# Hybrid encoder layer: parameters loaded as rows, other orders of the group steps and the hand-over, and all copies of transposed probabilities on VectorE

## The chip, the cores and the metric

The kernel runs on one core of one Trainium2 chip. The metric is the device time of one launch in microseconds (us). Before the change the median of three runs is 2056.54 us (2052.14 to 2057.65).

## The reference

One encoder layer over 2048 tokens of width 1024. After an RMS-norm one projection feeds two branches; their outputs are normalised, joined and projected; a mixture of experts follows. Cut to what is computed in the stage that changes:

```python
h = rmsnorm(x, ln1)
proj = h @ w_in                      # q 512 | k 128 | v 128 | xr 512 | gr 512
attn = windowed_attention(q, k, v)   # 8 query heads, 2 key heads of 64; 16 blocks of 128
                                     # queries against 3 key blocks; RMS-norm of q and k,
                                     # relative-position bias, one sink logit for each head
xc = centred_depthwise_conv(xr)      # 4 taps
r = sigmoid(xc @ w_a + b_a); i = sigmoid(xc @ w_i + b_i)      # per direction
a = exp(-8 * r * softplus(-lam)); u = sqrt(1 - a * a) * i * xc
h_f, h_b = scan(a, u), reverse_scan(a, u)
lru = (h_f + h_b) * gelu(gr)
x = x + concat(rmsnorm(attn), rmsnorm(lru)) @ w_out
x = x + hierarchical_moe(rmsnorm(x))
```

## The kernel before

`stage_branches` holds the normalisation, the input projection and both branches. The output projection and the experts come after it and are not touched. Each engine has its own instruction stream, written out by hand; the streams meet only by semaphores, and each engine works strictly in the order in which its stream is written. That order is what the change alters.

**Start.** SyncE (SP) issues the loads in order: x tiles 0 and 1 (`load_x`), the weight rows of the recurrent branch (L389), x tiles 2 and 3, twelve element-wise loads of per-channel parameters (L396: each element of `params` is 4 bytes on another partition), the gate weights (L403), the weights of q, k and v (L407), then one 2 MB store `s_bias` (L409), which spreads the bias rows, 8 partitions of `u_t`, over 128 rows each; behind it the attention gain, the sink, four loads of the q and k gains (L414, L415), the stores of the normalised x (`store_h`, L373) and, in the first step, the next x tile. `ln1_col` (L514) comes by a DMA of GpSimd. ScalarE (ACT) and VectorE (DVE) split weights and normalised x into a high and a low part: `high_w`/`low_w` for a weight row, `square_x`, `mean_x`, `norm_x`, `high_h`/`low_h` for an x tile. The bias row is made in `set_bias_row` (L795 to L799).

**Group steps.** `branch_schedule` runs steps g = 0 to 9 over eight groups of 256 tokens. A step has up to four parts: `proj` (g < 8: TensorE projects group g into xr and gr), `front` (group m = g-1: convolution `conv` in two halves, gate products `gate(0..3)` with sigmoids, gelu, decays, tanh, square, variance), `back` (group k = g-2: square root of `u_t` on ScalarE, `u_t * xi_f` and four forward scans on VectorE) and `following` (x tiles 2g+2 and 2g+3 are normalised, stored and the next ones loaded). PSUM banks `J_ps` (projections), `S_ps` (gates, later scores) and `T_ps` (transposes) are shared.

**Hand-over.** Steps 8 and 9 have no projection: ScalarE and VectorE prepare `q_hi` and `q_lo`, finish groups 6 and 7 and scan them. `attention_schedule` then begins: tile steps t = 0 and 1 (edge -2 and -1) only project q, k and v of tiles 0 and 1 and normalise q and k; the gate products of group 7 stand among tile 0's projections on TensorE.

**Attention tiles.** Tile step t does attention for block b = t-2 and the projections of tile t. In head i of 8: scores on TensorE, `neg` (the fused add, minimum and row maximum, L943, on VectorE), exponential on ScalarE (L717), transpose on TensorE (L1130), a copy of the transposed probabilities out of PSUM (`pT_copy`), product with v (L1140). The copies of even heads are VectorE's (L918), those of odd heads ScalarE's (L667). Between the heads stand parts of the backward recurrence: odd t: decays, tanh, square (`first`) and the output of the pair before (`third`); even t: variance, square root, `u_t * xi_f`, scans, addition of `h_f` (L998), product with `gel` (L1015), called `second`. At a tile's end VectorE writes `qT` (L1024), then `sink_dif` (L1028) and the scaling of the output. Twelve tiles run in a hardware loop of pairs (odd, even).

Of the kernel before, what the change touches and what calls it, by code (L numbers as in the profile page):

```python
# [27 lines left out]
P = 128  # L28
# [75 lines left out]
def stage_branches(nc, io, scr, keep, w_lo_tail, w_out_raw, w_out_in):  # L104
# [4 lines left out]
    with ctx:  # L109
# [9 lines left out]
        LEFT, WIDE = 2, GRP + 3  # L119
        ident = sb("ident", [P, P])  # L120
        ones = sb("ones", [P, HD])
        tiny = sb("tiny", [P, 1])
        ln1_col = sb("ln1_col", [P, DC])
        attn_gain = sb("attn_gain", [P, QW])
        q_gain = sb("q_gain", [P, 1])
        q_scale = sb("q_scale", [P, 1])
        k_gain = sb("k_gain", [P, 1])
# [3 lines left out]
        params = sb("params", [P, LC, NPAR])  # L131
# [60 lines left out]
        h_b = xc  # L192
        sq = x_pad[:, :, :, :].rearrange("p a c n -> p (a c n)")[:, 0:LC * GRP].rearrange("p (c n) -> p c n", n=GRP)
# [26 lines left out]
        ln1_in = sem("ln1_in")  # L220
        consts = sem("consts")
        params_in = sem("params_in")
# [104 lines left out]
        N_CONSTS = 6  # L327
# [20 lines left out]
        def lru_work(s, edge):  # L348


            first = s.parity == 1 and edge != NT - 1
# [12 lines left out]
        def _(sp):  # L364
# [54 lines left out]
            def step(g, proj, front, back, following):  # L419
                if g == NGRP - 1:  # L420
# [32 lines left out]
            sp.dma_start(bias[:, :, :], shifted).then_inc(bias_loaded, 16)  # L453
            sp.wait_ge(rb_stored, 16 * NGRP)
# [4 lines left out]
            load_group("xi_back", xi_f, 0, xi_in)  # L459
            sp.wait_ge(hf_stored, 16 * NGRP)  # L460
# [1798 lines left out]
```

## Time and profile before

| | us |
|---|---|
| median of three runs | 2056.54 (2052.14 to 2057.65) |
| time of the profiled execution | 2055.52 |
| its span | 2053.9 |
| TensorE busy | 1784.4 (87%) |
| VectorE busy | 1124.2 (55%) |
| ScalarE busy | 1075.5 (52%) |
| GpSimd busy | 326.8 (16%) |

The stage that changes takes the first 863 us: start 0 to 101, group steps 101 to 342, hand-over 342 to 411.5 (the first `neg` of head 0), the first attention tile to 440.9, the tiles with projections to 813, the last two to 863. The output projection and the experts take the rest. In a timeline row stand start, duration, engine, line, operation, names (out<-in), shapes, count and, in brackets, how long the engine was idle before it and what released it. In a row of a table by stretches stand the stretch, its length, busy time and instruction count of TensorE, its weight loads, VectorE, ScalarE and GpSimd, then the granted TensorE clock as a share of 2.4 GHz, the DMA share and GB/s.

### The profile page before, as it was taken

The numbers are of one execution on the slowest core, as the hardware profiler recorded it, in microseconds if no ns is written. First come the engines' busy times: TensorE is split into PE (matmuls) and PEld (weight loads), VectorE is DVE, ScalarE is ACT, GpSimd is POOL, SyncE is SP. The second block draws the span as 40 slices with busy tenths as digits, with TensorE's granted clock in tenths as the row PEclk, the third lists the DMA queues.
The fourth block names the chain that finished last, engine by engine and source line by source line (L and its number), as shares of the span: only waits on it lengthen the run. The fifth ranks groups of instructions, "written<-read, shape, count | busy, mean of one in ns | idle before, by whom it ended". The sixth has DMA issues, their size and how long they took to land. (4 is left out here: it accounts for less than half of the span.)

```text
span 2053.9 us, 32517 instructions
## 1 busy us (share of the span) xinstructions
PE 1784.4 (87%) x10566; PEld 1552.0 (76%) x10567; DVE 1124.2 (55%) x1815; ACT 1075.5 (52%) x1704; POOL 326.8 (16%) x433
## 2 busy tenths in 40 slices
PE   6098996588888988699995399999999999999997
PEld 6098996477777777478884388888888888888886
DVE  4144455355665556532245376688875847546452
ACT  3155767454455555411111276688875848556462
POOL 1000000010011001010004422222222222222221
PEclk9599998799999999799997599999999999999999
DMA  7533343433232331175554688799996979857651
GB/s 209 115 140 144 140 159 119 187 121 103 102 112 92 112 123 57 62 237 192 202 191 122 201 265 285 263 363 369 363 361 198 346 229 310 276 174 250 221 169 36
DMA packets 179931, 396.26 MB, mean 193 GB/s; under 512 B 24472, under 2 KB 50488, under 8 KB 179864
## 3 DMA queue, kind: packets, MB, share of 16 engines
q1 hardware_dynamic: 162888, 352.67, 49.2%
q0 software_dynamic: 16992, 42.92, 8.5%
q8 instruction: 31, 0.51, 0.1%
q14 instruction: 20, 0.16, 0.0%
HBM read 309.49 MB, written 95.73 MB: 197 GB/s over the span
## 5 line engine op out<-in xcount | busy, mean ns | idle before, releaser
L2035 DVE TENSOR_TENSOR ring_w_lo<-ring_raw,ring_w_hi 128x1024 fp32r<-128x1024 f32 x380 | 444.6, 1218 | 120.8 <-ACT ring_w_hi L1985 120.8
L1985 ACT CAST ring_w_hi<-ring_raw 128x1024 fp32r<-128x1024 f32 x372 | 370.9, 1048 | 0.0
L2103 PE MATMUL moe_U_ps<-ring_w_hi,moe_x_hi 128*128 128x256 f32 x752 | 215.0, 286 | 0.0
L2107 PE MATMUL moe_U_ps<-ring_w_hi,moe_x_lo 128*128 128x256 f32 x752 | 211.7, 281 | 0.0
L2106 PE MATMUL moe_U_ps<-ring_w_lo,moe_x_hi 128*128 128x256 f32 x752 | 211.2, 281 | 0.0
L1094 PE MATMUL J_ps<-h_area,w_hi 128*128 128x256 f32 x512 | 154.3, 301 | 51.9 <-DVE h_area L754 51.5
L2103 PE MATMUL moe_G_ps<-ring_w_hi,moe_x_hi 128*128 128x512 f32 x376 | 149.8, 399 | 2.8 <-DVE moe_x_lo L2040 2.8
L2103 PE MATMUL moe_Y_ps<-ring_w_hi,moe_h_hi 128*128 128x512 f32 x376 | 151.8, 404 | 0.0
L717 ACT ACTIVATE att_buf<-att_buf,neg_max 128x384 f32<-128x384 f32 (+1 forms) x128 | 76.8, 600 | 139.2 <-DVE neg_max L943 138.6
L2106 PE MATMUL moe_G_ps<-ring_w_lo,moe_x_hi 128*128 128x512 f32 x376 | 149.6, 398 | 0.0
L2107 PE MATMUL moe_G_ps<-ring_w_hi,moe_x_lo 128*128 128x512 f32 x376 | 149.5, 398 | 0.0
L2107 PE MATMUL moe_Y_ps<-ring_w_hi,moe_h_lo 128*128 128x512 f32 x376 | 149.2, 397 | 0.0
L2106 PE MATMUL moe_Y_ps<-ring_w_lo,moe_h_hi 128*128 128x512 f32 x376 | 148.8, 396 | 0.0
L1095 PE MATMUL J_ps<-h_area,w_hi 128*128 128x256 f32 x512 | 147.2, 287 | 0.0
L2106 PEld LDWEIGHTS moe_U_ps<-ring_w_lo,moe_x_hi 128*128 128x128 f32 x752 | 141.6, 188 | 2.3
L2103 PEld LDWEIGHTS moe_U_ps<-ring_w_hi,moe_x_hi 128*128 128x128 f32 x752 | 141.6, 188 | 2.0
L1094 PEld LDWEIGHTS J_ps<-h_area,w_hi 128*128 128x128 f32 x512 | 100.6, 197 | 54.3 <-DVE h_area L754 52.1
L2107 PEld LDWEIGHTS moe_U_ps<-ring_w_hi,moe_x_lo 128*128 128x128 f32 x752 | 141.5, 188 | 0.0
L1994 ACT CAST moe_h_hi<-moe_H_ps 128x256 fp32r<-128x256 f32 x94 | 35.0, 373 | 182.7 <-PE moe_H_ps L2125 182.7
L943 DVE CUSTOM_DVE_ANT_0 att_buf<-S_ps,bias,neg_sink 128x384 f32<-128x384 f32 (+1 forms) x128 | 76.2, 597 | 89.5 <-PE S_ps L1210 85.6
L1210 PE MATMUL S_ps<-kT,qT 128*128 (+2 forms) x256 | 116.3, 540 | 0.5 <-issue 0.5
L1925 POOL DMA_INDIRECT out<-moe_y_row,moe_add_row x49 | 80.5, 1643 | 220.5 <-ACT moe_y_row L2018 214.4
(317 smaller groups left out, 4104.6 us busy)
## 6 DMA issues: line engine op xcount, KB each, us to landing
ring_raw<-in_w_gate SPq DMA_DIRECT2D x64, 1024.0 KB, 8.1
ring_raw<-in_w_up SPq DMA_DIRECT2D x64, 1024.0 KB, 7.6
ring_raw<-in_w_down SPq DMA_DIRECT2D x64, 1024.0 KB, 9.6
x_in<-in_x SPq DMA_DIRECT2D x16, 512.0 KB, 5.5
s_h_hi<-h_area SPq DMA_DIRECT2D x16, 512.0 KB, 2.7
s_h_lo<-h_area SPq DMA_DIRECT2D x16, 512.0 KB, 3.9
h_area<-s_h_hi SPq DMA_DIRECT2D x16, 512.0 KB, 4.9
h_area<-s_h_lo SPq DMA_DIRECT2D x16, 512.0 KB, 6.1
```

The lines of the kernel that those rows point to most:

```text
L717: nc.scalar.activation(p_buf[i % 2][:, c0:c1], s_buf[i % 2][:, c0:c1], ACT.Exp, bias=neg_max[:, i:i + 1], scale=-1.0, accum_out=exp_sum[:, ...
L943: nc.vector.tensor_tensor_reduce(out=s_buf[i % 2][:, c0:c1], in0=S_ps[i % 2][:, c0:c1], in1=bias[:, i, c0:c1], scale=1.0, scalar=neg_sink[ ...
L1094: nc.tensor.matmul(branch_ps[jj], w_hi[:, c, cols], hi, start=c == 0, stop=False)
L1095: nc.tensor.matmul(branch_ps[jj], w_hi[:, c, cols], lo, start=False, stop=False)
L1210: nc.tensor.matmul(S_ps[i % 2][:, c0:c1], qT[par][:, i, :], kT[:, bass.ds(k0 + c0, c1 - c0)], start=True, stop=True).then_inc(scores_done, 1)
L1925: nc.gpsimd.indirect_dma_start(out=out, out_offset=bass.IndirectOffsetOnAxis(ap=add_row[1][:, 2:3], axis=0), in_=y_row[:, :], in_offset=No ...
L1985: nc.scalar.copy(w_hi[:, n, :], raw[:, n, :]).then_inc(w_hi_ready, 1)
L1994: nc.scalar.copy(h_hi[:, 2 * half:2 * half + 2, :], H_ps[half]).then_inc(h_hi_ready, 1)
L2035: nc.vector.tensor_tensor(w_lo[:, n, :], raw[:, n, :], w_hi[:, n, :], ALU.subtract).then_inc(w_ready, 1)
L2103: leading = nc.tensor.matmul(out, hi, w_hi[:, slot, cols], start=first, stop=False)
L2106: nc.tensor.matmul(out, hi, w_lo[:, slot, cols], start=False, stop=False)
L2107: return nc.tensor.matmul(out, lo, w_hi[:, slot, cols], start=False, stop=last)
```

## The change

Four edits in `stage_branches`, all of them order and place; the arithmetic is the same.

1. **Parameters as rows.** The twelve element-wise loads, the four gain loads and GpSimd's `ln1_col` go. Eleven DMAs, each with whole rows of 128 elements (the gains: 64), are issued from ScalarE's queue ahead of its first square, into `par_rows`; one TensorE transpose and one VectorE copy make `par_cols` (flag `params_ready`), and `params`, `ln1_col`, `q_gain` and `k_gain` become views of it. x tile 0's high part is made before the first weight row, x tile 1's after it; the bias product on TensorE comes after the transposes of tile 1.
2. **Group steps.** The square root of group k stands ahead of `high_h(2g+2)` and the gelus on ScalarE, the product `inputs(k)` ahead of `mean_x`, `low_h(2g+2)`, `norm_x` on VectorE.
3. **Hand-over.** Steps 8 and 9 return at once. Instead the end of groups 6 and 7 is written among the projections of tiles 0 and 1 on every engine. The first attention tile (edge 0) takes the backward decays, tanh and square as well (ScalarE at heads 1, 2, 3, the root at head 5), and its part `second` stands four heads later on VectorE. The load of the shifted bias is issued ahead of this work.
4. **Copies.** `pT_copy` is VectorE's for all heads, after `neg` of the next head; that of head 7 comes after `copy_qT`, and in even tiles after the product with `gel`.

The parameters, on SyncE, ScalarE and TensorE:

```diff
-            with nc.allow_non_contiguous_dma("per-channel parameters, 24 KB"):
-                for col, name, n in ((CONV, "conv_w", 4), (CONVB, "conv_b", 1), (BA, "lru_ba", 2), (BI, "lru_bi", 2),
-                                     (LAM, "lru_lambda", 2), (GAIN, "out_norm_lru", 1)):
-                    for k in range(n):
-                        sp.dma_start(params[:, :, col + k],
-                                     io[name][k, :].rearrange("(c p) -> p c", p=P)).then_inc(params_in, 16)
...
-            for g in range(GROUPS_KV):
-                part = slice(g * HD, (g + 1) * HD)
-                sp.dma_start(q_gain[part, :], io["q_norm"].rearrange("a d -> d a")).then_inc(consts, 16)
-                sp.dma_start(k_gain[part, :], io["k_norm"].rearrange("a d -> d a")).then_inc(consts, 16)
             store_h(0)
             store_h(1)
...
+            row = 0
+            for name, n in (("conv_w", 4), ("conv_b", 1), ("lru_ba", 2), ("lru_bi", 2), ("lru_lambda", 2), ("out_norm_lru", 1)):
+                act.dma_start(par_rows[row:row + n * LC, :], io[name].rearrange("k (c p) -> (k c) p", p=P)).then_inc(rows_in, 16)
+                row += n * LC
+            act.dma_start(par_rows[row:row + DC, :], io["ln1"].rearrange("a (c p) -> (a c) p", p=P)).then_inc(rows_in, 16)
+            for i, name in enumerate(("q_norm", "k_norm")):
+                for g in range(GROUPS_KV):
+                    act.dma_start(par_rows[row + DC + i:row + DC + i + 1, g * HD:(g + 1) * HD], io[name]).then_inc(rows_in, 16)
             square_x(0)
             square_x(1)
-            act.wait_ge(ln1_in, 16)
+            high_h(0)
+            act.wait_ge(params_ready, 1)
             for c in range(DC):
                 high_w(c)
                 if c == 0:
-                    high_h(0)
-                if c == 2:
                     high_h(1)
...
             transpose_x(0)
+            pe.wait_ge(rows_in, 16 * N_ROWS_IN)
+            nc.tensor.transpose(J_ps[3][:, 0:NROWS], par_rows[:, :], ident[0:NROWS, 0:NROWS]).then_inc(rows_T, 1)
+            transpose_x(1)
             pe.wait_ge(bucket_in, 32)
             nc.tensor.matmul(S_ps[0][0:HEADS, :], table[:, :], onehot, start=True, stop=True).then_inc(bias_mm, 1)
-            transpose_x(1)
```

The hand-over on ScalarE, then on TensorE (tiles 0 and 1):

```diff
+            root(last - 1)
+            square_k(0)
+            square_q(0)
+            gate(last, 0)
+            gate(last, 1)
+            copy_kT(0)
+            square_q(1)
+            gate(last, 2)
+            square_k(1)
+            gate(last, 3)
+            gelus(last)
+            copy_kT(1)
+            forward_decays(last)
+            root(last)
...
                 if edge == -2:
+                    project_kv(0, DC)
                     gate_products(NGRP - 1, 0)
+                    project_q(0, DC)
+                    gate_products(NGRP - 1, 1)
+                    transpose_qk()
+                    return
+                if edge == -1:
+                    project_q(0, DC)
+                    gate_products(NGRP - 1, 2)
                     project_kv(0, DC)
-                    gate_products(NGRP - 1, 1)
-                    project_q(0, DC // 2)
-                    gate_products(NGRP - 1, 2)
-                    project_q(DC // 2, DC)
                     gate_products(NGRP - 1, 3)
                     transpose_qk()
```

The tile step on VectorE:

```diff
-                    if i % 2 == 1 and attn:
+                    if i >= 1:
                         pT_copy(b, i - 1, c0, c1)
...
                 if proj:
-                    if edge == -2:
-                        dve.wait_ge(qT_zeroed, 2)
-                        dve.wait_ge(gain_ready, 2)
...
+                    copy_qT(t, par)
+                for i in range(HEADS - LATE, HEADS):
+                    second_part(i)
                 if attn:
-                    wait(dve, neg_ready, 8 * b + 8)
+                    pT_copy(b, HEADS - 1, c0, c1)
                     nc.vector.tensor_tensor(sink_dif[:, :], sink[:, :], neg_max[:, :], ALU.add).then_inc(sink_dif_ready, 1)
```

In a group step, on ScalarE (`u_t<-u_t,tiny` is the square root, `h_area<-T_ps` the high part of x tile 2g+2, `x_pad<-J_ps` the copy of xr), before:

```order
L552 ACTIVATE junk,x_sum<-x_in 128x1024
L586 COPY x_pad<-J_ps 128x2x256
L561 CAST h_area<-T_ps 128x1024
L622 ACT_TABLE_LOAD
L622 ACTIVATE gel<-J_ps 128x512 x2
L627 ACT_TABLE_LOAD
L627 ACTIVATE u_t<-u_t,tiny 128x1024
L586 COPY x_pad<-J_ps 128x2x256
```

and after:

```order
L566 ACTIVATE junk,x_sum<-x_in 128x1024
L603 COPY x_pad<-J_ps 128x2x256
L617 ACT_TABLE_LOAD
L617 ACTIVATE u_t<-u_t,tiny 128x1024
L575 CAST h_area<-T_ps 128x1024
L611 ACT_TABLE_LOAD
L611 ACTIVATE gel<-J_ps 128x512 x2
L603 COPY x_pad<-J_ps 128x2x256
```

The root and its table load moved from behind the gelus to the front of the high part.

In the hand-over, on VectorE, the rows from group 7's gated inputs (`xi_f<-xi_f,xc`) to the end of tile 0's query scaling before (the rest of tile 0's q and k work and all of tile 1's follow behind them):

```order
L895 TENSOR_TENSOR xi_f<-xi_f,xc 128x1024
L898 TENSOR_TENSOR xi_b<-xi_b,xc 128x1024
L901 SCALAR_TENSOR_TENSOR u_t<-u_t,r_f 128x1024
L863 TENSOR_TENSOR u_t<-u_t,xi_f 128x1024
L871 SCALAR_TENSOR_TENSOR h_f<-a_t,carry_f,u_t 128x256 x4
L874 COPY carry_f<-h_f 128x4
L907 TENSOR_SCALAR q_scale<-q_gain 128x1
L908 TENSOR_SCALAR neg_sink<-sink 128x8
L974 TENSOR_REDUCE q_sum<-q_sq 128x8
L977 TENSOR_SCALAR q_rstd<-q_sum 128x8
L990 TENSOR_TENSOR q_row<-J_ps,q_rstd 128x2x4x64
```

and the rows of after from tile 1's key scaling to the first `neg` (`att_buf,neg_max<-...`):

```order
L999 TENSOR_TENSOR k_row<-J_ps,k_rstd 128x128
L925 TENSOR_TENSOR xi_f<-xi_f,xc 128x1024
L927 TENSOR_TENSOR xi_b<-xi_b,xc 128x1024
L1009 TENSOR_SCALAR qT<-T_ps,q_scale 64x512 x2
L906 SCALAR_TENSOR_TENSOR u_t<-u_t,r_f 128x1024
L901 TENSOR_TENSOR u_t<-u_t,xi_f 128x1024
L917 SCALAR_TENSOR_TENSOR h_f<-a_t,carry_f,u_t 128x256 x4
L920 COPY carry_f<-h_f 128x4
L1099 ISA att_buf,neg_max<-S_ps,bias,neg_sink 128x256
```

The q and k work of both tiles moved ahead of group 7's last steps; its scan now stands right before the first `neg`.

At the end of an even attention tile, on VectorE (`xc<-xc,gel` is the product with gel, `att_buf<-J_ps` a copy of probabilities), before:

```order
L943 ISA neg_max 128x1
L918 COPY att_buf<-J_ps 128x384
L1008 TENSOR_TENSOR k_row<-J_ps,k_rstd 128x128
L1015 TENSOR_TENSOR xc<-xc,gel 128x1024
L81 ISA
L1024 TENSOR_SCALAR qT<-T_ps,q_scale 64x512 x2
L1028 TENSOR_TENSOR sink_dif<-sink,neg_max 128x8
```

and after:

```order
L1099 ISA neg_max 128x1
L1046 COPY att_buf<-J_ps 128x384
L999 TENSOR_TENSOR k_row<-J_ps,k_rstd 128x128
L1089 TENSOR_TENSOR xc<-xc,gel 128x1024
L81 ISA
L1009 TENSOR_SCALAR qT<-T_ps,q_scale 64x512 x2
L1046 COPY att_buf<-J_ps 128x384
L1132 TENSOR_TENSOR sink_dif<-sink,neg_max 128x8
```

Head 7's copy, before on ScalarE beside this, now stands behind `qT` and ahead of `sink_dif`.

## Rows read from the trace of the kernel before

**Rows 1.** Table by stretches: stages, the start's stall, one end of tile.

```profile
0.00:101.00 101.00, 35.37 (x227) 31.78 (x228) 26.46 (x51) 23.66 (x35) 9.01 (x20) 0.77 0.62 160
101.00:342.00 241.00, 227.27 (x1664) 218.53 (x1664) 118.00 (x231) 149.54 (x259) 7.87 (x13) 0.97 0.40 145
342.00:411.50 69.50, 31.67 (x140) 26.24 (x140) 34.08 (x61) 39.94 (x72) 4.68 (x4) 0.72 0.43 164
...
440.90:813.00 372.10, 335.61 (x1983) 277.20 (x1981) 222.92 (x539) 193.64 (x474) 37.09 (x38) 0.93 0.30 103
...
50.00:80.00 30.00, 1.73 (x15) 1.52 (x13) 0.00 (x0) 0.00 (x0) 0.00 (x0) 0.59 0.48 54
...
608.00:614.50 6.50, 6.50 (x25) 5.51 (x24) 4.07 (x9) 3.33 (x9) 0.56 (x1) 0.51 0.63 212
```

**Rows 2.** Waits, 0 to 110 us: total, times, longest (us).

```profile
ACT junk L552 <- DMA x_in<-in_x: 66.9, 4, 53.3
...
PE J_ps L1094 <- DVE h_area L754: 51.5, 2, 49.1
```

**Rows 3.** Timeline of SP's queue, start: when each issue began and took.

```profile
19.91 2.08 SPq L396 DMA_DIRECT2D params<-in_conv_w  x4
...
36.72 0.86 SPq L409 DMA_DIRECT2D s_bias<-u_t  x1
...
56.21 4.65 SPq L411 DMA_DIRECT2D sink<-in_attn_sink  x1
60.91 4.64 SPq L414 DMA_DIRECT2D q_gain<-in_q_norm  x1
...
87.59 1.20 SPq L368 DMA_DIRECT2D x_in<-in_x  x1
```

**Rows 4.** Timeline of VectorE, start: scaling of x tile 1.

```profile
10.88 4.21 DVE L748 TENSOR_SCALAR x_in<-x_in,x_scale 128x1024 f32<-128x1024 f32 x1 [0.67 <-POOL x_scale L101]
```

**Rows 5.** Timeline of VectorE in one group step.

```profile
191.04 1.22 DVE L863 TENSOR_TENSOR u_t<-u_t,xi_f 128x1024 f32<-128x1024 f32 x1
```

**Rows 6.** Timelines of the same step, ScalarE, then TensorE.

```profile
193.79 1.06 ACT L552 ACTIVATE junk<-x_in 128x1024 bf16<-128x1024 f32 x1 [6.02 <-DMA x_in<-in_x]
...
197.24 2.50 PE L1073 MATMUL S_ps<-xc,gates 128*128 128x256 f32 x8 [3.17 <-ACT xi_f L600]
```

**Rows 7.** Timeline of TensorE in the hand-over.

```profile
357.74 3.78 PE L1073 MATMUL S_ps<-xc,gates 128*128 128x256 f32 x8 [15.96 <-DVE xc L841]
...
393.83 1.08 PE L1180 MATMUL T_ps<-ident,q_row 128*128 128x128 f32 x4 [18.29 <-DVE k_row L1008]
...
394.78 0.78 PE L1152 MATMUL J_ps<-h_area 128*128 128x512 f32 x1
...
402.77 0.28 PE L1166 MATMUL J_ps<-kv_hi,h_area 128*128 128x256 f32 x1
```

**Rows 8.** Timeline of ScalarE, hand-over: gelus of group 7, last sigmoid.

```profile
353.27 1.28 ACT L622 ACT_TABLE_LOAD   x1
354.56 1.09 ACT L622 ACTIVATE gel<-J_ps 128x512 f32<-128x512 f32 x2
...
375.95 0.47 ACT L600 ACTIVATE xi_b<-S_ps,params 128x256 f32<-128x256 f32 x1
```

**Rows 9.** Timeline of VectorE: end of group 7's scan, first neg.

```profile
388.58 0.17 DVE L874 COPY carry_f<-h_f 128x4 f32<-128x4 f32 x1
...
411.51 0.48 DVE L943 CUSTOM_DVE_ANT_0 att_buf<-S_ps,bias,neg_sink 128x256 f32<-128x256 f32 x1 [0.31 <-PE S_ps L1210]
```

**Rows 10.** Groups by line, 440.9 to 813: count | busy, mean ns | idle before.

```profile
L1130 PE MATMUL J_ps<-ident,att_buf 128*128 128x128 f32 x312 | 54.6, 286 | 30.6 <-ACT att_buf L717 18.4 <-ACT att_buf L667 12.2
...
L918 DVE COPY att_buf<-J_ps 128x384 f32<-128x384 f32 x52 | 28.8, 554 | 27.2 <-PE J_ps L1130 27.2
```

**Rows 11.** Timeline of VectorE at the end of an even tile.

```profile
607.36 1.21 DVE L1015 TENSOR_TENSOR xc<-xc,gel 128x1024 f32<-128x1024 f32 x1
608.50 1.52 DVE L1024 TENSOR_SCALAR qT<-T_ps,q_scale 64x512 f32<-64x512 f32 x2
```

More of the change, by code:

```diff
@@ L348, in lru_work @@
         def lru_work(s, edge):
-            first = s.parity == 1 and edge != NT - 1
+            first = s.parity == 1 and edge not in (-1, NT - 1)
             second = s.parity == 0 and edge != -2
@@ L512, in _ @@
             minus_half = keep["minus_half"]
-            with nc.allow_non_contiguous_dma("one gain for each input channel, 4 KB"):
-                nc.gpsimd.dma_start(ln1_col[:, :], io["ln1"].rearrange("a (c p) -> p (a c)", p=P)).then_inc(ln1_in, 16)
             nc.gpsimd.dma_start(onehot, io["bucket_onehot"]).then_inc(bucket_in, 16)
@@ new lines, in gelus, with root @@
+            def gelus(m):
+                if m:
+                    act.wait_ge(gel_stored, 16 * m)
+                for pair in range(2):
+                    act.wait_ge(branch_mm, 2 * LC * m + LC + 2 * pair + 2)
+                    nc.scalar.activation(gel[:, 2 * pair:2 * pair + 2, :],
+                                         J_ps[2 + pair][:, :].rearrange("p (c n) -> p c n", n=GRP),
+                                         ACT.Gelu_apprx_tanh).then_inc(gelu_done, 1)
+            def root(n):
+                wait(act, var_ready, n + 1)
+                nc.scalar.activation(u_t[:, :, :], u_t[:, :, :], ACT.Sqrt, bias=tiny[:, 0:1]).then_inc(root_ready, 1)
@@ L611, in step @@
                 if following:
                     square_x(2 * g + 3)
[L613 to L614 removed]
+                copy_xr(g, 0)
+                if back:
+                    root(k)
                 if following:
@@ L617, in step @@
                 if front:
[L618 to L629 removed]
+                    gelus(m)
+                copy_xr(g, 1)
                 if following and 2 * g + 4 < NT:
@@ L685, in tile_step @@
                         nc.scalar.copy(a_hi[:, :, :], T_view[:, 0:QW // P, :]).then_inc(ah_ready, 1)
-                    if i == 1 and second:
-                        wait(act, var_ready, NGRP + n + 1)
-                        nc.scalar.activation(u_t[:, :, :], u_t[:, :, :], ACT.Sqrt, bias=tiny[:, 0:1]).then_inc(root_ready, 1)
+                    if edge == 0:
+                        if i in (1, 2, 3):
+                            first_part(2 * i + 1)
+                        if i == 5:
+                            root(NGRP + n)
+                    elif i == 1 and second:
+                        root(NGRP + n)
+                    if first:
+                        first_part(i)
                     if i == 2 and third:
@@ new lines, in copy_qT @@
+            def copy_qT(t, par):
+                wait(dve, qkT_done, t + 1)
+                wait(dve, scores_done, 8 * (t - 1))
+                for g in range(GROUPS_KV):
+                    part = slice(g * HD, (g + 1) * HD)
+                    nc.vector.tensor_scalar(qT[par][part, g * QPK:(g + 1) * QPK, :], T_view[part, 0:QPK, :],
+                                            q_scale[part, 0:1], None, ALU.mult).then_inc(qT_ready, 1)
+            last = NGRP - 1
+            conv(last, 0)
@@ new lines, in _ @@
+            conv(last, 1)
+            for c in range(DC):
+                dve.wait_ge(q_hi_ready, c + 1)
+                nc.vector.scalar_tensor_tensor(q_lo[:, c, :], q_raw[:, c, :], ln1_col[:, c:c + 1],
+                                               q_hi[:, c, :], ALU.mult, ALU.subtract).then_inc(q_ready, 1)
+            sum_k(0)
+            scale_k(0)
+            inputs(last - 1)
+            sum_q(0)
+            scan_forward(last - 1)
+            scale_q(0)
+            dve.wait_ge(qT_zeroed, 2)
@@ L910, in low_a @@
+            dve.wait_ge(gain_ready, 2)
+            copy_qT(0, 0)
+            sum_q(1)
+            scale_q(1)
+            sum_k(1)
+            scale_k(1)
+            gated_inputs(last)
+            copy_qT(1, 1)
+            variance(last)
+            inputs(last)
+            scan_forward(last)
             def low_a(b):
```

475 lines of the change are left out of this document (247 added, 228 removed).

## Prediction

> **What bounds the kernel now.** I read the table by stretches first, because the change touches only the stage up to 863 us and the 87% of TensorE over the whole span says little about it. The reader is to see in [rows 1] that the group steps (101 to 342 us) and the attention tiles (440.9 to 813) keep TensorE busy for 227 of 241 and 336 of 372 us, so that there an edit can cost easily and gain little, while the start is busy for 35 of 101 us and the hand-over for 32 of 69.5. Idle TensorE is what edits 1 and 3 can take. The waits [rows 2] name the start's: one wait of 49.1 us, whose end was x tile 4 landing (ScalarE waited 53.3 us). The queue of SP [rows 3] says why the load was late: issued at 87.59. Up to 36.72 us an issue of a parameter load takes 0.52 us (four in 2.08); behind the 2 MB store `s_bias` each takes 4.65, whether it moves the sink or 64 elements of a gain. So SP isn't paying for the loads but waiting for room behind the store. In the middle of that time (50 to 80 us) the DMA share is 0.48 and the rate 54 GB/s [rows 1]: 2 MB at that rate is 39 to 41 us; ending near 82, where SP's long steps end, its data began near 41, some 4 us after its issue, behind the q, k and v weights.
>
> The DMA share is also what the Trainium skill makes of the store ("DMA: Bandwidth & Descriptors", "Why a DMA increments its semaphore by 16 and not by 1"): a transfer uses the largest number of engines, up to 16, that divides the slowest dimension of both sides, here 8. The 0.48 agrees.
>
> **Part 1, parameters as rows.** Removed: 12 issues on SP (19.91 to about 26.6, [rows 3] for the first four), four issues behind the store and one on GpSimd. Priced at their face, the four gains are 4 x 4.65 = 18.6 us ahead of the x load. I don't take that: the slots go to the stores of h, and their data and the x load's lie behind `s_bias` on the same engines in any case. What counts is when `s_bias` starts. Without 12 issues SP has the gate, q, k and v weights queued about 5.7 us earlier, but then it must wait for the masked bias row, which VectorE has today at 30.2. ScalarE now issues 11 DMAs before its first square; at 0.52 each they take 5.7 us, of which about 3.4 lie past the arrival of x tile 0. With the parameter transpose, the later bias product and the weight rows behind both x tiles, the row comes at 34.5 by my replay of the streams. So the store is issued at 34.5, not 36.72, and its data begin about 2 us later, no longer behind the weights: 36.7 instead of 41, 4.3 us earlier; 2.2 if they lag the issue as today, 5.7 if the row is there in time. I take 4.3, and 1.0 for the shorter queue behind it: **-5.3 us**, bounds -8 and -1. TensorE's first block ends some 3.6 us later by the same replay; the 49.1 us wait covers this, and without it it would be on the path.
>
> The scaling of x tile 1 took 4.21 us [rows 4], against 0.75 of its sister rows, with two GpSimd memsets under it. By the Trainium skill ("SBUF — State Buffer", "Who interferes with whom") GpSimd and VectorE share a port pair that one holds for a whole instruction; the trace agrees. By that rule x tile 1 keeps its 4.2 us wherever its scaling meets the memsets again, and the store comes 4.3 us earlier; if it slips behind them, the full 5.7. The sum has the former.
>
> **Part 2, group steps.** Nothing is added; the root and `u_t * xi_f` go ahead of the x tile. The product is 1.22 us [rows 5], and `low_h(2g+2)` stands behind it, so the store of h, the next x load on SP, its square on ScalarE (which waits 6.02 us for it [rows 6]), the first sigmoid behind that, and TensorE's gate products, which wait 3.17 us for the sigmoid [rows 6], all come about 1.2 us later. In g = 2 to 5 this wait is open (3.38, 2.16, 2.18 in the others by the same view): 4 x 1.2 = 4.8. Group 6 has less of it, +0.7; in group 7, which loads nothing, the scan is earlier, -0.3. The recurrence gets its input earlier, but its scans are not waited for in these steps. **+5 us**, bounds +2 (the load's landing hides part) and +7.
>
> **Part 3, hand-over.** TensorE waits here 15.96 us for the convolution and 18.29 us for tile 0's `k_row` [rows 7]. The end of group 7's scan is 388.75 and the first `neg` 411.51 [rows 9]: 22.8 us in which only q and k of tiles 0 and 1 are prepared. All of that goes ahead of the scan. It isn't free: (a) ScalarE squares tile 0's queries before the first sigmoid, and the projection waits for `q_lo`, which now stands behind the convolution: sigmoids +3.8 us; (b) tile 1's query projection (24 products, 394.78 to 402.77, 8.0 us, 7.2 with less of it at half clock [rows 7]) and its square stand before the third gate, 4.0 of them not under other work. The last sigmoid, today at 375.95 [rows 8], moves by 7.8. (c) The gelus of group 7, 1.28 + 1.09 [rows 8], and a key copy come before the decays: +2.7. So the first `neg` is at 388.75 + 7.8 + 2.7 = 399.2 instead of 411.51: -12.3. What is late next is the recurrence chain itself (decays, variance, root, scan). Given back: the first attention tile now holds the backward decays on ScalarE and scans, addition, product and the copies at its end on VectorE, +3.4 on its 29.4 us. **-8.9 us**, bounds -14 (tile 1's projection wholly in the idle time) and -3 (half clock through the hand-over, whose mean is 0.72 [rows 1], and a later r_back load).
>
> **Part 4, copies.** 52 copies in the loop stretch go from ScalarE to VectorE at 554 ns each [rows 10], about 2.2 us of VectorE time a tile; VectorE is busy for 223 of 372 us [rows 1], so the time as such fits. The ends of tiles decide. Today ScalarE copies head 7 while VectorE does `k_row`, the gel product (1.21) and `qT` (1.52) [rows 11]; now the copy stands behind them, and TensorE's last product and the next tile's first scores wait for it: +0.95 in odd and +1.45 in even tiles by replay. Half of that dissolves in TensorE's waits for the first probabilities of the next tile (its transposes wait 18.4 us for exponentials in the stretch [rows 10]); what doesn't is 0.55 in the chain to `sink_dif` each time. A second new wait: the copy of head 1 now holds VectorE until that transpose, with `u_t * xi_f` and the `neg` of head 3 behind it, about 0.3, mostly covered. The gain is bounded by the 12.2 us that transposes wait for ScalarE's copies [rows 10], and most of these waits are for something else that was just as late. I take +1.2 a pair over 6.5 pairs, **+8 us**, bounds +3 and +16, and +0.5 for the two last tiles.
>
> **Sum.** -5.3 + 5.0 - 8.9 + 8.0 + 0.5 = -0.7, on the profiled execution's 2055.5: 2054.8. The median of the runs is 1.0 above that execution: **2055.8 us**.
>
> **Rivals.**
> A. *The short loads cost their own time.* If the four gains' 4.65 us each and a share of the sink's are the price of tiny elements, the x load comes 18.6 + 5.7 = 24 us earlier. For it: the 0.52 us loads have left by 26.6 and could be queued as well. Against: the sink's load, of another shape, costs the same. It gives 2055.8 + 5.3 - 24 = 2037. Chance 0.1.
> B. *Tile ends cool the clock: slower.* At 608 to 614.5 the granted clock is 0.51, its lower level [rows 1], after TensorE idled 2.2 us at the end of an even tile; 6.5 us at half speed are some 3 us of loss against the full level. The change lengthens this idle time by about 1.4 us. If every odd end too now falls to the half level, which it doesn't today, six or seven ends cost another 3 each: 8 + 20 = +28 at worst, +18 if a half of them fall. The point from which it decides is whether an odd tile's end idles as long as an even one's does today. With +18 in place of +8 it gives 2066, with +13 2061. Chance 0.2.
> C. *Copies neutral, hand-over full.* ScalarE's relief is worth what VectorE's queue costs: part 4 is +2, part 3 -12. It gives 2046.7. For it: 12.2 us of waits for copies. Against: the head 7 copy's plain place at the end of the queue. Chance 0.25.
> D. *The start gets nothing.* The rows, issued ahead of everything on ScalarE, land late or delay x tile 0 so much that `s_bias` starts no earlier or 1 us later. Then +1 instead of -5.3: 2062. Chance 0.1.
>
> **Numbers.** My sum 0.35, A 0.1, B 0.2, C 0.25, D 0.1. A measurement of this kernel can't tell less than 0.3% (6.2 us) from no change. Faster: A, nearly all of C, a little of the sum: 0.36. Same: the sum, most of D, a tenth of C and B: 0.42. Slower: most of B, half of D: 0.22. The range leaves out A and B's far end: 2040 to 2068. The sum's own range, from its terms taken to their likelier halves, is 2048 to 2062.
>
> **What would show it.** Start: one TensorE wait of 45 to 50 us; the sink's issue still 4.6; x tile 4 landing near 88. If it lands near 70, A. Group steps: stretch of 245 rather than 241 us, the gate products' waits 1.2 longer. Hand-over: head 0's `neg` 11 to 13 us nearer to the end of the group steps, the scan right before it. Loop: a pair 58.5 instead of 57.3 us; head 7's transposed copy ending after `qT`, then TensorE's product; at the odd ends a clock of 0.5 would be B. The largest errors would come from a DMA landing that I moved by replay alone (x tiles, r_back) and from the clock in the hand-over.

## The result and the profile after

| | median us (runs) | against before |
|---|---|---|
| before | 2052.53 (2049.23 to 2057.65, 6) | |
| changed | 2066.45 (2062.82 to 2071.44, 6) | 1.0069 (95%: 1.005 to 1.0087) |

The change makes the kernel 14 us slower. The forecast was 2055.8, next to no change; 2066 was the number of rival B, which had a chance of 0.2. The profiled execution of the changed kernel has a span of 2061.2 us against 2053.9. These two differ by 7.3 us and the medians by 13.9, since the execution profiled before the change was 3.0 us above its median and the one after 3.6 below; the table below divides the 7.3. The ratios of the runs below are against executions of the kernel before that were made beside them, whose medians lie between 2050.9 and 2055.3 us.

I cut both spans at the same events: the square of x tile 4 on ScalarE, group 6's product `xi_b<-xi_b,xc`, which is the last one before the hand-over, the first `neg` ([rows 9] before) and the first and last `sink_dif`, which ends an attention tile. In the timelines of the kernel before, ScalarE first, then VectorE:

```profile
93.32 1.06 ACT L552 ACTIVATE junk<-x_in 128x1024 bf16<-128x1024 f32 x1 [53.31 <-DMA x_in<-in_x]
...
343.06 1.22 DVE L898 TENSOR_TENSOR xi_b<-xi_b,xc 128x1024 f32<-128x1024 f32 x1
...
436.82 0.17 DVE L1028 TENSOR_TENSOR sink_dif<-sink,neg_max 128x8 f32<-128x8 f32 x1
...
856.58 0.15 DVE L1028 TENSOR_TENSOR sink_dif<-sink,neg_max 128x8 f32<-128x8 f32 x1
```

and of the changed kernel:

```profile
86.89 1.06 ACT L566 ACTIVATE junk<-x_in 128x1024 bf16<-128x1024 f32 x1 [45.01 <-DMA x_in<-in_x]
...
339.23 1.22 DVE L927 TENSOR_TENSOR xi_b<-xi_b,xc 128x1024 f32<-128x1024 f32 x1
...
392.93 0.48 DVE L1099 CUSTOM_DVE_ANT_0 att_buf<-S_ps,bias,neg_sink 128x256 f32<-128x256 f32 x1
...
420.55 0.16 DVE L1132 TENSOR_TENSOR sink_dif<-sink,neg_max 128x8 f32<-128x8 f32 x1
...
865.99 0.16 DVE L1132 TENSOR_TENSOR sink_dif<-sink,neg_max 128x8 f32<-128x8 f32 x1
```

| stretch | before | after | difference | forecast |
|---|---|---|---|---|
| start, to x tile 4 | 93.3 | 86.9 | -6.4 | -5.3 |
| group steps | 249.7 | 252.3 | +2.6 | +5.0 |
| hand-over, to the first neg | 68.5 | 53.7 | -14.8 | -12.3 |
| first attention tile | 25.3 | 27.6 | +2.3 | +3.4 |
| 15 attention tiles | 419.8 | 445.4 | +25.7 | +8.5 |
| the rest | 1197.3 | 1195.2 | -2.1 | 0 |

The changed kernel is 16 us ahead when its first attention tile ends and loses 26 in the fifteen that follow. The pair of tiles that was 57.3 us long (581.25 to 638.54) is 61.7 (572.28 to 634.02). Of the 25.7 us 5.3 fall on the last tile (18.0 us before, 23.3 after).

The end of an odd tile in the changed kernel, VectorE first, then TensorE:

```profile
631.87 1.53 DVE L1009 TENSOR_SCALAR qT<-T_ps,q_scale 64x512 f32<-64x512 f32 x2 [0.97 <-PE T_ps L1287]
633.43 0.56 DVE L1046 COPY att_buf<-J_ps 128x384 f32<-128x384 f32 x1
...
631.90 0.78 PE L1246 MATMUL J_ps<-x_in,att_buf 128*128 x6
634.04 1.34 PE L1246 MATMUL J_ps<-x_in,att_buf 128*128 x6 [1.36 <-DVE att_buf L1046]
635.17 1.59 PE L1320 MATMUL S_ps<-kT,qT 128*128 x2
```

The same place in the kernel before, TensorE:

```profile
637.01 1.62 PE L1140 MATMUL J_ps<-x_in,att_buf 128*128 x12
638.47 0.86 PE L1210 MATMUL S_ps<-kT,qT 128*128 x2
```

Six products take 0.78 us ahead of the wait and 1.34 behind it, and the scores 1.59 instead of 0.86. The tables by stretches show the clock in the changed kernel, at an even end and then ahead of and behind the wait of the odd one:

```profile
600.20:610.40 10.20, 8.83 (x29) 7.39 (x30) 6.71 (x16) 3.87 (x11) 0.68 (x2) 0.50 0.58 206
630.00:634.00 4.00, 2.23 (x19) 1.98 (x18) 2.95 (x7) 1.34 (x4) 0.23 (x1) 1.00 0.08 33
634.00:637.00 3.00, 2.96 (x10) 2.26 (x11) 1.27 (x5) 0.93 (x3) 0.00 (x0) 0.55 0.00 0
```

and in the kernel before:

```profile
634.00:637.00 3.00, 2.27 (x18) 1.95 (x18) 1.40 (x5) 2.15 (x7) 0.62 (x1) 1.00 0.42 169
637.00:640.50 3.50, 3.50 (x22) 2.92 (x21) 2.71 (x6) 1.25 (x4) 0.00 (x0) 1.00 0.00 0
```

Before, TensorE was busy for 2.27 of the last 3 us of an odd tile and stayed at 2.4 GHz. Now it is busy for 2.23 of 4 and goes on at 1.2 GHz (0.55 is a mean with a little of the upper level). At the even end it is at the lower level for some 10 us, before for some 7 (608.10 to 615.00, granted clock 0.51).

That is rival B, but not in its full form. Over the 3.3 us behind each of the seven odd ends the granted clock is 0.54, 1.00, 0.59, 0.55, 1.00, 1.00 and 1.00 in the changed kernel, and 1.00 at all seven before. TensorE waits equally long at all seven (1.27 to 1.37 us), and two ends later the products behind the wait run at the upper level:

```profile
696.22 0.88 PE L1246 MATMUL J_ps<-x_in,att_buf 128*128 x6 [1.37 <-DVE att_buf L1046]
...
696.20:699.50 3.30, 3.28 (x17) 2.62 (x17) 1.38 (x5) 0.93 (x3) 0.56 (x1) 1.00 0.00 0
```

Why three ends fall and four don't stays open.

### The profile page after: what moved, and what is told of

Its sections match the earlier page's. It is cut to its first block and busy times, and to the rows that moved or that the text cites. A ratio compares the mean times of both kernels' runs of the same rounds, so it can differ in the third digit from the quotient of the medians.

```text
span 2061.2 us, 32518 instructions
## 1 busy us (share of the span) xinstructions
PE 1796.8 (87%) x10567; PEld 1559.4 (76%) x10568; DVE 1153.0 (56%) x1880; ACT 1051.2 (51%) x1640; POOL 332.6 (16%) x432
## 5 line engine op out<-in xcount | busy, mean ns | idle before, releaser
L1200 PE MATMUL J_ps<-h_area,w_hi 128*128 128x256 f32 x512 | 154.5, 302 | 49.1 <-DVE h_area L810 41.5
L1246 PE MATMUL J_ps<-x_in,att_buf 128*128 (+1 forms) x736 | 112.1, 294 | 18.1 <-DVE att_buf L1046 17.8
L1320 PE MATMUL S_ps<-kT,qT 128*128 (+2 forms) x256 | 120.8, 559 | 2.5 <-DVE qT L1009 2.5
L1246 PEld LDWEIGHTS J_ps<-x_in,att_buf 128*128 128x128 f32 x736 | 107.0, 218 | 20.7 <-DVE att_buf L1046 20.7
```

Source lines behind the costliest of these rows:

```text
L1200: nc.tensor.matmul(branch_ps[jj], w_hi[:, c, cols], hi, start=c == 0, stop=False)
L1246: last = nc.tensor.matmul(O_ps[:, i * HD:(i + 1) * HD], pT_buf[i % 2][:, c, :], v_all[:, bass.ds((b - 1 + c) * KW + g * HD, HD)], start=c ...
L1320: nc.tensor.matmul(S_ps[i % 2][:, c0:c1], qT[par][:, i, :], kT[:, bass.ds(k0 + c0, c1 - c0)], start=True, stop=True).then_inc(scores_done, 1)
```

## Which copies cost: the split kernels

The changed kernel with the copies of heads 1, 3, 5 and 7 back on ScalarE:

```diff
                                              accum_out=exp_sum[:, i:i + 1]).then_inc(probs_ready, 1)
+                        if i - 1 in (1, 3, 5):
+                            pT_copy(b, i - 1, c0, c1)
...
                 if attn:
+                    pT_copy(b, HEADS - 1, c0, c1)
                     wait(act, sink_dif_ready, b + 1)
```

> The changed kernel with the copies of odd heads back on ScalarE (start, group steps and hand-over as changed). My theory: the changed kernel is 16 us ahead at the second attention tile and loses 23 to 25 us in the tiles, all of it by part 4. Then a pair of tiles returns from 61 to 62 us to 57.3 and the time is 2066.5 - 24 = 2042 us, 0.5% below the kernel before. Rival: the tiles got longer by the order of other steps on VectorE (q and k steps ahead of the scans); then the pair stays above 60 us and the time near 2064 us.

Measured: 2040.8 us, 0.995 of before (0.9934 to 0.9967). The 15 tiles take 422.5 us by trace (422.96 to 845.50), nearly as before the change (419.8); the last tile takes 21.5 us there too, so its 5.3 us aren't the copies' alone. So part 4 is the whole loss, and the other three parts together are a gain of some 10 us. Two further kernels divide the four copies. In the first ScalarE has head 7's alone, in the second heads 1, 3 and 5:

```diff
                     copy_kT(t)
                 if attn:
+                    pT_copy(b, HEADS - 1, c0, c1)
                     wait(act, sink_dif_ready, b + 1)
```

```diff
+                        if i - 1 in (1, 3, 5):
+                            pT_copy(b, i - 1, c0, c1)
```

> The changed kernel with only head 7's copy back on ScalarE. Theory 1 (place of the last copy: it waits behind qT, TensorE idles at the tile's end and falls to 1.2 GHz): the pair is near 58 us and the time near 2046 us. Theory 2 (copies of heads 1, 3, 5 hold VectorE while the transpose isn't there): the pair stays near 60.5 us, the time near 2062 us. From the trace, neg of head 3 in even tiles is 1.2 us later after the first scores, the ends 1.3 and 1.6 us longer: I expect about 2050 us.

> The complement: copies of heads 1, 3, 5 on ScalarE, head 7's on VectorE behind qT. Theory 1: pair near 61 us, time near 2062 us, the half clock at the end of odd tiles stays. Theory 2: near 2046 us. I expect about 2058 us.

Measured: 2051.7 us, 1.0011 (0.9998 to 1.0025), and 2071.6 us, 1.0103 (1.0076 to 1.0131). By trace the 15 tiles take 422.4 us with head 7's copy on ScalarE and 453.9 with it on VectorE and the other three on ScalarE. So theory 1 holds: wherever the other three are, head 7's copy on VectorE costs, 0.6% with them on VectorE (1.0011 to 1.0069) and 1.5% with them on ScalarE (0.995 to 1.0103), against the 2058 to 2062 us I had written for the latter. It isn't the whole loss by the medians, though. With head 7's copy on ScalarE, the three others on VectorE cost 0.6% as well (0.995 to 1.0011, intervals apart), 11 us that the two traces don't show (the profiled execution of e2 was the fastest of its ten, that of e1 the slowest of its four). With head 7's copy on VectorE the three on ScalarE come out slower (1.0069 to 1.0103), but these intervals overlap. The effects don't add up, and how the three copies cost stays open.

The place can be moved without leaving VectorE: all copies there, head 7's ahead of `qT`.

```diff
+                if attn:
+                    pT_copy(b, HEADS - 1, c0, c1)
                 if proj:
                     copy_qT(t, par)
                 for i in range(HEADS - LATE, HEADS):
                     second_part(i)
                 if attn:
-                    pT_copy(b, HEADS - 1, c0, c1)
                     nc.vector.tensor_tensor(sink_dif[:, :], sink[:, :], neg_max[:, :], ALU.add).then_inc(sink_dif_ready, 1)
```

> The changed kernel, all copies on VectorE, but head 7's ahead of qT. If the place of the last copy behind qT is what cost (the last product and the idle TensorE wait for it), about half of the 15 us that head 7's copy on ScalarE gave comes back: 2055 to 2060 us. If qT, now 0.6 to 1 us later, holds the next scores instead, the time stays near 2066 us.

Measured: 2050.1 us, 0.9985 (0.9966 to 1.0004); the 15 tiles take 432.2 us. Two lines in another order make the changed kernel 16 us faster. The wait that `qT` now has for the copy costs less than the wait that the copy had for `qT`.

Last, part 4 on the kernel before, without the other three:

```diff
-                    if i % 2 == 1 and attn:
+                    if i >= 1 and attn:
                         pT_copy(b, i - 1, c0, c1)
...
-                    wait(dve, neg_ready, 8 * b + 8)
+                    pT_copy(b, HEADS - 1, c0, c1)
                     nc.vector.tensor_tensor(sink_dif[:, :], sink[:, :], neg_max[:, :], ALU.add).then_inc(sink_dif_ready, 1)
```

> The kernel before with part 4 alone: all copies on VectorE, head 7's behind qT and the gel product. If part 4 costs what the split gave back (2066.5 to 2040.8, 25 us), it gives about 2051 + 25 = 2076 us, 1.2% slower. If part 4 is dear only with the changed order of the q and k steps, or only after the new hand-over, it stays under 2062 us.

Measured: 2084.3 us, 1.0135 (1.0117 to 1.0153). The 15 tiles take 447.3 us. The loss doesn't need the new order of the q and k steps.

## How much of it is the clock

Four matmuls whose result nobody reads, in the idle time of the tile's end:

```diff
                 if proj:
+                    for _ in range(2):
+                        nc.tensor.matmul(S_ps[0][:, 0:KEYS], ident[:, :], bias[:, 0, :], start=True, stop=True)
                     transpose_qk()
                 if attn:
                     probs_T(HEADS - 1)
                     probs_v(HEADS - 2)
+                    for _ in range(2):
+                        nc.tensor.matmul(S_ps[0][:, 0:KEYS], ident[:, :], bias[:, 0, :], start=True, stop=True)
                     probs_v(HEADS - 1)
```

> The changed kernel with four matmuls of no use (ident times bias, 384 columns, into S_ps, overwritten by the next scores) in TensorE's idle time at each tile's end, two ahead of the q and k transposes and two ahead of head 7's product. If the lower clock is a large part of the loss, the granted clock stays at its upper level at the ends of odd tiles, and the time falls by 5 to 15 us from 2066.5 although work is added. If the loss is waiting alone, the clock may rise but the time stays or grows by up to 1.5 us a tile (to 2085 us).

Measured: 2050.8 us, 0.9992 (0.9976 to 1.0007). With more work it is 16 us faster than the changed kernel. Its table by stretches, around an even and an odd end:

```profile
598.00:612.00 14.00, 12.54 (x67) 8.95 (x66) 11.71 (x28) 4.82 (x13) 2.17 (x2) 1.00 0.41 150
628.00:642.00 14.00, 13.98 (x72) 10.12 (x72) 10.12 (x26) 6.38 (x14) 1.25 (x2) 1.00 0.19 67
```

The clock stays at 2.4 GHz through both, and the 15 tiles take 431.2 us instead of 445.4. So the lower clock costs at least these 14 us, since the fillers only add work. But not all of that is the change's: the kernel before is at the lower level at its even ends too, and the fillers lift these as well. What the change adds is read from the tables of the 15 tiles, first before, then after:

```profile
436.82:856.58 419.76, 372.12 (x2165) 304.92 (x2165) 251.41 (x613) 217.77 (x534) 38.76 (x41) 0.92 0.29 100
...
420.55:865.99 445.44, 386.85 (x2173) 316.94 (x2173) 279.94 (x673) 195.33 (x476) 44.31 (x41) 0.88 0.28 95
```

TensorE's work is the same (the counts differ by a few missing records), but it is busy for 14.7 us longer, at a mean clock of 0.88 instead of 0.92, and idle for 11.0 us longer. So about 15 of the 25.7 us are the lower clock and 11 the waiting itself.

## The group steps

The kernel before with part 2 alone:

```diff
                 if following:
                     square_x(2 * g + 3)
...
+                if back and proj:
+                    act.wait_ge(var_ready, k + 1)
+                    nc.scalar.activation(u_t[:, :, :], u_t[:, :, :], ACT.Sqrt, bias=tiny[:, 0:1]).then_inc(root_ready, 1)
                 if following:
                     high_h(2 * g + 2)
```

> The kernel before with part 2 alone: the square root and u_t * xi_f ahead of the x tile in the group steps. My forecast was +5 us (2 to 7); the traces with and without it on the changed kernel say +1 to +3. Theory: 100 to 342 us grow by 2 to 5 us and the time by as much. Rival: none or a gain.

Measured: 2060.2 us, 1.0025 (1.0013 to 1.0037), or +5.4 us on the median of before beside it (2054.8). By trace its group steps take 256.2 us (92.90 to 349.08) against 249.7. TensorE's waits between 101 and 342 us in this kernel:

```profile
PE S_ps L1081 <- ACT xi_f L600: 11.9, 5, 3.3
PE J_ps L1102 <- ACT gel L625: 5.7, 5, 1.2
```

and in the kernel before:

```profile
PE S_ps L1073 <- ACT xi_f L600: 13.5, 7, 3.4
```

The sum came out right by luck, for its mechanism was wrong. The wait for the sigmoids, which I had growing by 1.2 us in each step, went from 13.5 to 11.9 us. What is new is a wait of up to 1.2 us, five times, for the gelus, which the root with its table load now stands ahead of: TensorE needs their PSUM banks for the second half of its projection. The changed kernel shows the same (11.6 us for the sigmoids, 6.2 for the gelus).

The reverse, the old order in the split kernel (on VectorE `inputs(k)` goes back ahead of the scan):

```diff
-                if back:
-                    root(k)
                 if following:
                     high_h(2 * g + 2)
                 if front:
                     gelus(m)
+                if back:
+                    root(k)
```

> The split kernel (changed, copies of odd heads on ScalarE) with the square root and u_t * xi_f of the group steps back in their old places. In the traces the group steps took 2.6 us more after the change where I had forecast 5. If my reason holds (the x tile's low part stands 1.2 us later in each step), the group steps get 2 to 5 us shorter and the time goes from 2040.8 to about 2038 us. Rival: the recurrence then comes later and the steps take as long or longer, 2041 to 2044 us.

Measured: 2042.3 us, 0.9938 (0.9922 to 0.9954), where the split kernel has 0.995 (0.9934 to 0.9967). The ratios differ by 0.0012 in the direction expected, but their intervals overlap; by trace the group steps are 251.4 us (86.70 to 338.12) against 254.4 (86.34 to 340.70), with no wait for the gelus.

## The start: what the bias store is bound by

In the changed kernel SP's queue reads:

```profile
31.82 0.86 SPq L407 DMA_DIRECT2D s_bias<-u_t  x1
32.73 14.17 SPq L408 DMA_DIRECT2D attn_gain<-in_out_norm_attn  x1
46.94 4.55 SPq L409 DMA_DIRECT2D sink<-in_attn_sink  x1
51.53 4.53 SPq L377 DMA_DIRECT2D s_h_hi<-h_area  x1
...
76.93 1.02 SPq L372 DMA_DIRECT2D x_in<-in_x  x1
```

The 512 KB stores of h took the slots of the gains and cost the same 4.5 us. That is the end of rival A: the step is the backlog's, whatever is issued. The store went out at 31.82 (I had 34.5), 4.9 us earlier than before. The bias row was there 1.6 us later than before, not 4.3, and the scaling of x tile 1 met GpSimd's memsets again, but for 3.27 us:

```profile
13.37 3.27 DVE L804 TENSOR_SCALAR x_in<-x_in,x_scale 128x1024 f32<-128x1024 f32 x1
...
31.62 0.17 DVE L854 MEMSET u_t<- 8x128 f32 x1
```

Next I moved the store alone, in the kernel before, to ScalarE's queue.

```diff
             square_x(2)
+            act.wait_ge(bias_masked, 2)
+            act.dma_start(scr["bias"], bias_row[:, None, :].to_broadcast([HEADS, P, RELS])).then_inc(bias_spread, 16)
```

> The kernel before with one issue moved: the 2 MB bias store goes from ScalarE's queue instead of SP's. If SP's 4.65 us steps and the late x tile are back-pressure of this store on one queue (my theory), the sink's and the gains' issues take about 0.5 us each, x tile 4 is issued near 45 us instead of 87.6, TensorE's wait of 49.1 us shrinks to 5 to 20 us, and the time falls by 25 to 40 us, to about 2018 us. If the short loads cost their own time (rival A), the four gains and the sink still take 4.65 us each and the gain is under 20 us. If the store holds the same DMA engines whatever queue it comes from, the issues are short but x tile 4 still lands after 80 us, and the time stays at 2051 us.

Measured: 2050.5 us, 0.9978 (0.9963 to 0.9993): 4.7 us, not 25 to 40. Its SP queue and ScalarE, with the store first:

```profile
29.49 1.30 ACTq L576 DMA_DIRECT2D s_bias<-u_t  x1
...
33.08 33.79 SPq L407 DMA_DIRECT2D qkv_raw<-in_w_in  x8
...
74.44 0.60 SPq L413 DMA_DIRECT2D k_gain<-in_k_norm  x1
...
81.98 1.20 SPq L368 DMA_DIRECT2D x_in<-in_x  x1
...
87.98 1.06 ACT L550 ACTIVATE junk<-x_in 128x1024 bf16<-128x1024 f32 x1 [48.80 <-DMA x_in<-in_x]
```

The store now goes out 7.2 us earlier, ahead of the weights of q, k and v. A gain load costs 0.60 us once the store is nearly through, but these weights ahead of the gains are held for 33.8 us. So it isn't the order in one queue. The third reading of my expectation holds: the store holds something that all loads need, whatever queue it comes from. I took the 8 of 16 engines that it uses for what is held, and wrote it as eight stores whose slowest dimension is 128:

```diff
-            sp.dma_start(scr["bias"], bias_row[:, None, :].to_broadcast([HEADS, P, RELS])).then_inc(bias_spread, 16)
+            for h in range(HEADS):
+                sp.dma_start(scr["bias"][h:h + 1], bias_row[h:h + 1, None, :].to_broadcast([1, P, RELS])).then_inc(bias_spread, 16)
```

> The kernel before with the one 2 MB bias store written as eight stores of 256 KB, one for each head, at the same place on the same queue. Moving the store to ScalarE's queue brought x tile 4 only from 93.3 to 88.0 us, so it isn't the queue's order alone. My theory now: the one store uses 8 of 16 DMA engines, since its source has 8 partitions, and they are what all later loads wait for. Eight stores with a slowest dimension of 128 rows use all 16: the 2 MB take about 20 us instead of 41, x tile 4 lands near 73 us, TensorE's wait of 49.1 us shrinks to about 30, and the time falls by about 20 us. If the store is bound by its 2 KB pieces on the memory side or the source partition, it takes 40 us again and the time stays within 5 us of before.

Measured: 2089.6 us, 1.0159 (1.0136 to 1.0182), 35 us slower. Its queue, then the table by stretches, and last a stretch of the kernel before in which the store from 8 partitions runs nearly alone:

```profile
37.34 57.89 SPq L410 DMA_DIRECT2D s_bias<-u_t  x8
...
55.00:65.00 10.00, 0.00 (x0) 0.00 (x0) 0.00 (x0) 0.00 (x0) 0.00 (x0) 0.50 0.91 27
...
60.00:70.00 10.00, 0.00 (x0) 0.00 (x0) 0.00 (x0) 0.00 (x0) 0.00 (x0) 0.50 0.47 49
```

Nearly all engines are taken (share 0.91) and the rate is 27 GB/s, where the store from 8 partitions has 49. So more engines don't help; what is left is the source, from which each of the eight stores reads one partition, or the pieces of 2 KB that both write. By the Trainium skill ("SBUF — State Buffer", "Door 1: The DMA port swizzle (why `[64,N]` ≈ `[32,N]`)") a transfer's rate hangs on how many of 16 ports its partitions reach, four neighbours share one, and 16 ports make 435 GB/s. An estimate from the page's figure is 435 / 16 = 27 GB/s for one partition and 54 for eight neighbours; the traces agree with 27 for one and have 49 for eight.

The last step reads the 2 MB from DRAM, after a store of 16 KB; it writes the same pieces of 2 KB:

```diff
+            row_ap = scr["bias"][:, 0:1, :]
+            sp.dma_start(row_ap, bias_row[:, None, :]).then_inc(bias_spread, 16)
+            sp.wait_ge(bias_spread, 16)
+            for p0, p1 in ((1, 113), (113, P)):
+                sp.dma_start(scr["bias"][:, p0:p1, :].rearrange("h p r -> p h r"),
+                             row_ap.rearrange("h p r -> p h r").to_broadcast([p1 - p0, HEADS, RELS])).then_inc(bias_spread, 16)
```

> The kernel before with the bias rows first stored as 16 KB and the 2 MB then written from there, DRAM to DRAM, with 112 rows as the slowest dimension (two DMAs in place of one). Theory: the rate of the store was set by the reads of few on-chip partitions (8: 49 GB/s; 1: 33 GB/s with all engines busy at 0.89). Then the 2 MB now take under 20 us, x tile 4 lands near 70 us instead of 93 and the time falls by about 20 us to 2034 us. Rival: 2 KB pieces are slow from anywhere; then x tile 4 lands at 90 us or later and the time is 2050 us or more.

Measured: 2024.4 us, 0.9878 (0.985 to 0.9906), 27 us faster than before. SP's queue, ScalarE's wait and TensorE's:

```profile
42.67 1.57 SPq L413 DMA_DIRECT2D s_bias<-s_bias  x2
...
45.39 1.45 SPq L416 DMA_DIRECT2D sink<-in_attn_sink  x1
...
55.83 0.45 SPq L368 DMA_DIRECT2D x_in<-in_x  x1
...
65.44 1.06 ACT L557 ACTIVATE junk<-x_in 128x1024 bf16<-128x1024 f32 x1 [26.76 <-DMA x_in<-in_x]
...
PE J_ps L1099 <- DVE h_area L759: 25.0, 2, 22.7
```

TensorE's one wait is 22.7 us instead of 49.1, and the sink's load takes 1.45 us instead of 4.65. The time gained is the wait's, and the 2 KB pieces aren't what was slow. The new store differs in two things, its source and its 16 engines instead of 8; e9 had 16 engines too and was slower, so the source decides, though eight partitions with 16 engines were not tried.

## Versions that beat both kernels

Each starts from rows, new hand-over, split copies and the old group order (e7). The bias store in eight parts behind the loads of x tiles 4, 5 and 6 (heads 3 to 5 stand behind `load_x(2 * g + 5)` in the same way):

```diff
                     if 2 * g + 4 < NT:
                         load_x(2 * g + 4)
+                    if g == 0:
+                        sp.wait_ge(bias_masked, 2)
+                    for h in {0: range(0, 3), 1: range(6, 8)}.get(g, ()):
+                        sp.dma_start(scr["bias"][h:h + 1], bias_row[h:h + 1, None, :].to_broadcast([1, P, RELS])).then_inc(bias_spread, 16)
```

> Rows, the new hand-over, split copies and the old group order, with the bias store as eight stores of 256 KB that are issued behind the loads of x tiles 4, 5 and 6 (3, 3 and 2). If the store's backlog is all that makes the start wait, x tile 4 lands near 45 us, TensorE's one long wait is gone and the time falls from about 2040 by 30 to 40 us, to about 2005 us. If something else is late next (the log decays on VectorE, 21 small steps behind ScalarE's exponential, or x tile 5 behind three stores), some 5 to 15 us of it come back: 2010 to 2020 us.

Measured: 2038.0 us, 0.9905 (0.9878 to 0.9932). x tile 4 was there at 46.6 us as expected, but tile 5 only at 78.2 and tile 6 at 105.5: the one wait became three. The same with the loops of e4, once round each (`range(1)`):

> The same with two matmuls of no use at each tile's end (one ahead of the q and k transposes, one ahead of head 7's product). With the split copies odd ends keep the upper clock and even ends fall to the lower one for some 6 us. If the fillers hold the clock there, it is 5 to 15 us below the one without them; if they only delay, up to 10 us above.

Measured: 2028.9 us, 0.9867 (0.9848 to 0.9887), 9 us below. The same fillers on e7, with the bias store as before:

> Rows, new hand-over, split copies, old group order, and two matmuls of no use at each tile's end. Against the same without them (0.9938 of before, about 2042 us): if the lower clock at even ends (some 6 us at half speed in each of 6 to 7) costs about 3 us each, 10 to 15 us less, 2028 us; e13 against e12 (2028.9 and 2038.0) had 9. If the fillers' own work delays as much, no difference.

Measured: 2037.8 us, 0.9942 (0.9923 to 0.9961), no different from e7's 0.9938; its runs spread from 2030.5 to 2044.9. So whether fillers pay with split copies stays open: one pair of kernels says 9 us, the other nothing, though in the traces of both pairs the tiles are 3 to 4 us shorter with them. That kernel with the store from DRAM (the diff of e14):

> The same as e16_split_fill with the bias written from DRAM as in e14_bounce. If both effects add, 2028 - 18 = 2010 us; the start has less to give after the rows (its wait is 41 us there): between 2008 and 2020 us.

Measured: 2009.4 us, 0.9801 (0.9769 to 0.9834), 2% below the kernel before. ScalarE's longest wait for x is 16.2 us there.

## Why the prediction was wrong, by its own steps

- **Bound.** Right: tiles and group steps could only lose much, start and hand-over only gain.
- **Part 1**, -5.3: -6.4. The store went out 2.7 us earlier than my replay had it. Rival A, 24 us, is excluded by the 4.5 us that a store of h takes in a gain's slot. The mechanism given, entries behind the store on the same engines, was half right: the loads are held by the store on any queue (e8), but its rate is set by the source partitions (e9, e14).
- **Part 2**, +5: +2.6 in the changed kernel's trace, +5.4 alone (e6). The wait named, for the sigmoids, didn't grow; the one for the gelus came, up to 1.2 us each. That was in the order of ScalarE's stream and I left it out.
- **Part 3**, -12.3 and +3.4: -14.8 and +2.3. The mechanism was right, the size 2.5 us short, and all of it in one term. I had the last sigmoid 7.8 us later; measured from group 6's product it came 5.3 us later (377.44 in the row below, 375.95 in [rows 8]). From there to the first `neg` it took 15.5 us, as forecast (12.8 + 2.7).

```profile
377.44 0.47 ACT L629 ACTIVATE xi_b<-S_ps,par_cols 128x256 f32<-128x256 f32 x1
```

- **Part 4**, +8 and +0.5: +25.7. This is the term that failed, and with it the sign. I had the new wait (the last product behind head 7's copy, behind `qT`) and its place. I let half of it dissolve in later waits and gave the clock's answer to it to rival B, at 0.2, although [rows 1] showed the half level after an idle end and I had worked out that each end would be idle for longer. In its place the tiles show 14.7 us more of busy time at the lower clock and 11.0 more of idle time: the wait too was larger than the 8.5. B had +18 for this part, from six or seven odd ends of which half fall. Three of seven fell, but for under 4 us each, and the even ends stayed low for longer, which B didn't have.
- **Range and chances.** 2066.45 lies in 2040 to 2068, at its edge. That B's number is the measured one is partly luck: by the traces part 4 cost 7 us more than B had, and the other parts were 9 us better than forecast, while the medians lie 6.6 us further apart than the traces. B, or a part of it, should still have been the likeliest, since the same working that gave the wait made every end idle for longer.

## What to carry to other kernels

Where the trace shows TensorE at 1.2 GHz after one idle stretch, price every edit that lengthens a like stretch with the half level in the sum, not as a tail. What a PSUM copy costs hangs on what stands ahead of it in its engine's stream: two lines in another order were worth 16 us here. A 2 MB store that read 8 partitions held every later load for some 40 us; the same bytes spread from DRAM gave back 27 us.

## What the runs showed of the hardware that I had not expected

- A store read from 8 neighbouring partitions moved 49 GB/s, from one partition 27, with a DMA share of 0.47 and 0.91; a high share can be waiting. From another queue it held the loads of SP just the same (e8).
- Four needless matmuls of 384 columns at a tile's end made the changed kernel 16 us faster (e4).
- Nearly the same wait (1.27 to 1.37 us) at the end of every odd tile was followed by the lower clock at three of seven ends.
